# Mixer stage of a two-block network: GpSimd's work between two weight products moved to VectorE and interleaved with its convolution taps

## The diff under test

In the mixer GpSimd keeps the lower parts of halves 2 and 3 of w_in2, the loads of the gate weights, the router and its bias, and from half 16 on the lower parts and square sums of w_out2. VectorE takes over the lower parts of halves 4 to 15 (twelve), all sixteen scalings, the square sums of the norm before (`sum_both`), the finishing of X and the lower parts of the mixed LRU features, and does the first of these at fixed places between its taps. The mean and the variance products of the layer norm move up to just behind the twelfth and the thirteenth half. In the mixed features the convolution's half now comes first and the LRU's second, so w_out2's rows are no longer rolled on the host, and ScalarE's order follows. Lines of "..." mark what is cut.

```diff
@@ -924,16 +924,15 @@
                 if j == 11:
                     lru_gates()
                     convolve(0)
-                if j == 13:
                     conv_mean()
-                if j == 14:
+                if j == 12:
                     conv_variance()
 
             s0 = 2 * SLOT0[2, "w_out2"]
             for j in range(8):
                 s = s0 + j
                 wait_half(s)
-                product(s, MIX, NL, ready=(lambda k: pe.wait_ge((mix_lo, mix_loc)[k // 4], k % 4 + 1)) if j == 0 else None)
+                product(s, MIX, NL, ready=(lambda k: pe.wait_ge((mix_loc, mix_lo)[k // 4], k % 4 + 1)) if j == 0 else None)
@@ ScalarE
             conv_gate(8)
             raw(10)
+            conv_gate(10)
             raw(11)
-            conv_gate(10)
+            first_taps(2)
 
             for j in range(8):
                 t, g = j // 2, j % 2
                 act.wait_ge(gpe, j + 1)
                 act.activation((LA, LU)[g][:, t, :], ps[2 + (j % 4) // 2][:, 512 * (j % 2):512 * (j % 2) + 512],
                                ACT.Sigmoid, bias=vcol(("b_r", "b_i")[g], t)).then_inc(gact, 1)
-            first_taps(2)
             act.wait_ge(r_lam, 1)
             for t in range(4):
                 act.wait_ge(gact, 2 * t + 1)
@@ -1455,35 +1454,42 @@
             for t in range(4):
                 act.wait_ge(lth, t + 1)
                 act.activation(LA[:, t, :], LA[:, t, :], ACT.Exp, scale=lam8[:, 7, t:t + 1]).then_inc(lexp, 1)
+            for t in range(4):
+                act.wait_ge(lm2, t + 1)
+                act.activation(TH[:, t, :], TH[:, t, :], ACT.Sqrt).then_inc(lsq, 1)
             for n, t in enumerate(PE_CONV):
                 act.wait_ge(conv_p, TAPS * (n + 1))
                 act.activation(CV[:, t, :], ps[n][:, NL:2 * NL], ACT.Identity, bias=vcol("conv_b", t)).then_inc(conv_kp, 1)
-            raw(12)
-            for t in range(4):
-                act.wait_ge(lm2, t + 1)
-                act.activation(TH[:, t, :], TH[:, t, :], ACT.Sqrt).then_inc(lsq, 1)
-            raw(13)
-            lru_gelu(0)
             for t in range(4):
                 act.wait_ge(lnc, t + 1)
                 act.wait_ge(lscan, t + 1)
                 act.activation(TH[:, t, :], CV[:, t, :], ACT.Square).then_inc(lns, 1)
-            raw(14)
-            lru_gelu(1)
-            raw(15)
-            lru_gelu(2)
-            lru_gelu(3)
+            raw(12)
             act.wait_ge(lnm, 2)
             act.activation(LNR, ps[3][:, 0:NL], ACT.Sqrt, bias=epsc[:, 0:1], scale=2.0).then_inc(lnr, 1)
-            for t in range(4):
-                act.wait_ge(ylru, t + 1)
-                act.activation(in_blocks(MIX[0][:, t, :]), in_grid(LH[:, t, :]), ACT.Copy).then_inc(mix_hi, 1)
+            raw(13)
             for t in range(4):
                 act.wait_ge(lnn, t + 1)
                 act.activation(CV[:, t, :], CV[:, t, :], ACT.Silu, scale=vcol("ln_g", t), bias=vcol("ln_b", t))\
                    .then_inc(yconv, 1)
                 act.wait_ge(yconv, t + 1)
-                act.activation(in_blocks(MIX[0][:, 4 + t, :]), in_grid(CV[:, t, :]), ACT.Copy).then_inc(mix_hi, 1)
+                act.activation(in_blocks(MIX[0][:, t, :]), in_grid(CV[:, t, :]), ACT.Copy).then_inc(mix_hi, 1)
+
+            def lru_upper(t):
+
+                act.wait_ge(ylru, t + 1)
+                act.activation(in_blocks(MIX[0][:, 4 + t, :]), in_grid(LH[:, t, :]), ACT.Copy).then_inc(mix_hi, 1)
+
+            lru_gelu(0)
+            lru_gelu(1)
+            raw(14)
+            lru_upper(0)
+            lru_upper(1)
+            raw(15)
+            lru_gelu(2)
+            lru_gelu(3)
+            lru_upper(2)
+            lru_upper(3)
@@ GpSimd
-            def sum_both(m):
-
-                for x in range(2):
-                    pool.wait_ge(both_sq, 2 * m + x + 1)
-                    sq = SQP[:, 2 * x + m % 2, :]
-                    if m == 0:
-                        nc.gpsimd.tensor_copy(SUMS[:, x, :], sq).then_inc(both_sums, 1)
-                    else:
-                        pool.wait_ge(both_sums, 2 * m - 1 + x)
-                        nc.gpsimd.tensor_tensor(SUMS[:, x, :], SUMS[:, x, :], sq, ALU.add).then_inc(both_sums, 1)
...
-                            elif j % 4 >= 2:
-                                sum_both(2 * (j // 4) + j % 2)
...
-            nc.gpsimd.memset(UC[:, :, 0:TAPS - 1], 0.0)
...
-            def scale_half(i):
...
-            def finish_x(m):
-
-                pool.wait_ge(rs_kept, 2)
-                pool.wait_ge(y2_lo, 8)
-                nc.gpsimd.tensor_tensor(X[:, m, 0:NL], X[:, m, 0:NL], RS1, ALU.mult).then_inc(xr_ok, 1)
...
-            for j in range(16):
-                if j == 12:
-                    scale_half(11)
+            for j in range(2):
                 lower(s0 + j + 2)
-                if j and j != 12:
-                    scale_half(j - 1)
-                if j < 8:
-                    lo = (j % 2) * HD
-                    for g in range(2):
-                        pool.dma_start(WB[lo:lo + HD, g, j // 2, lo:lo + HD], lru_w[g, j]).then_inc(wb_in, 16)
-                if 4 <= j < 12:
-                    finish_x(j - 4)
-            scale_half(15)
+            for j in range(8):
+                lo = (j % 2) * HD
+                for g in range(2):
+                    pool.dma_start(WB[lo:lo + HD, g, j // 2, lo:lo + HD], lru_w[g, j]).then_inc(wb_in, 16)
             pool.dma_start(WR[:, :, :].rearrange("p k n -> p (k n)"), router).then_inc(r_in, 16)
             pool.dma_start(rb[:, :], router_b).then_inc(r_in, 16)
-            for t in range(4):
-                pool.wait_ge(mix_hi, t + 1)
-                nc.gpsimd.tensor_tensor(in_blocks(MIX[1][:, t, :]), in_grid(LH[:, t, :]),
-                                        in_blocks(MIX[0][:, t, :].bitcast(fp32)), ALU.subtract).then_inc(mix_lo, 1)
+            pool.wait_ge(lo_done, splits(s0 + 15))
+            for j in range(16, 18):
+                lower(s0 + j)
@@ VectorE
+            def sum_both(m):
+
+                for x in range(2):
+                    dve.wait_ge(both_sq, 2 * m + x + 1)
+                    sq = SQP[:, 2 * x + m % 2, :]
+                    if m == 0:
+                        nc.vector.tensor_copy(SUMS[:, x, :], sq).then_inc(both_sums, 1)
+                    else:
+                        dve.wait_ge(both_sums, 2 * m - 1 + x)
+                        nc.vector.tensor_tensor(SUMS[:, x, :], SUMS[:, x, :], sq, ALU.add).then_inc(both_sums, 1)
...
+                                if m:
+                                    sum_both(m - 1)
+                                if m == KD - 1:
+                                    sum_both(m)
...
+            nc.vector.memset(UC[:, :, 0:TAPS - 1], 0.0)
...
-            convolve(0, 2, TAPS)
-            convolve(1, 2, 16)
+            def lower_weights(s):
+
+                dve.wait_ge(hi_done, splits(s))
+                dve.wait_ge(lo_done, splits(s - 1))
+                nc.vector.tensor_tensor(part(1, s), raw_half(s), part(0, s).bitcast(fp32), ALU.subtract).then_inc(lo_done, 1)
+
+            def scale_half(i):
+
+                if 2 <= i < 14:
+                    lower_weights(2 * SLOT0[2, "w_in2"] + i + 2)
+                kind, t = MIX_HALVES[i]
+                dve.wait_ge(evac["A"], evacuated("A", 2 * SLOT0[2, "w_in2"] + i))
+                dve.wait_ge(rs_kept, 1)
+                half = RW[:, i % 4, :]
+                if i == 4:
+                    nc.vector.memset(XL[:, :, 0:LTAPS - 1], 0.0)
+                if kind in "gl":
+                    nc.vector.tensor_tensor(half, half, RS, ALU.mult).then_inc(scaled, 1)
+                elif kind == "x":
+                    nc.vector.tensor_tensor(in_grid(XL[:, t, LTAPS - 1:LTAPS - 1 + NL]), in_blocks(half), in_blocks(RS),
+                                            ALU.mult).then_inc(scaled, 1)
+                else:
+                    gate_half = RW[:, (i - 1) % 4, :]
+                    dve.wait_ge(sig_ok, (1, 2, 4, 3)[t])
+                    nc.vector.tensor_tensor(gate_half, gate_half, RS, ALU.mult).then_inc(scaled, 1)
+                    dve.wait_ge(scaled, SCALED["s", t])
+                    nc.vector.tensor_tensor(in_grid(UC[:, t, TAPS - 1:TAPS - 1 + NL]), in_blocks(half), in_blocks(gate_half),
+                                            ALU.mult).then_inc(scaled, 1)
+
+            scale_half(0)
+            scale_half(1)
+            convolve(0, 2, 10)
+            scale_half(2)
+            scale_half(3)
+            convolve(0, 10, 17)
+            scale_half(4)
+            convolve(0, 17, 24)
+            scale_half(5)
+            convolve(0, 24, TAPS)
+            scale_half(6)
+            convolve(1, 2, 8)
+            scale_half(7)
+            convolve(1, 8, 15)
+            scale_half(8)
+            convolve(1, 15, 20)
             short_convolution()
-            convolve(1, 16, TAPS)
+            scale_half(9)
```

(42 more changed lines are left out.)

## What the kernel has to compute

```python
h = _rmsnorm(x, g_mix[i])                      # x: output of the first block, itself a norm
z = h @ w_in[i]                                # 1024 x 2048
conv_v, conv_g, lru_x, lru_g = jnp.split(z, ...)          # 512 columns each
y_conv = _conformer_conv(conv_v, conv_g, ...)  # silu(layernorm(conv31(v * sigmoid(g))))
xr = _causal_depthwise_conv(lru_x, lru_conv_w[i], ...)    # width 4
y_lru = _rglru(xr, lru_w_r[i], ...) * jax.nn.gelu(lru_g)  # two gate products, then a linear recurrence
x = x + jnp.concatenate([y_conv, y_lru], axis=-1) @ w_out[i]
```

## Baseline

| What | Value |
|---|---|
| time, median of 3 runs | 3120.69 us |
| profiled execution: time / span | 3120.83 / 3119.0 us |
| granted TensorE clock, mean over the span | 0.967 |
| TensorE matmul busy | 2902.2 us (93%) |
| VectorE busy | 973.1 us (31%) |
| ScalarE busy | 920.4 us (30%) |
| GpSimd busy | 927.3 us (30%) |

### One profiled run, no edit

The page is one execution under the profiler, slowest core; times in us unless marked ns, Lnnn a source line. Parts: engine busy times, 40 slices in busy tenths (PEclk is TensorE's granted clock), DMA queues, the critical chain, the costliest instruction groups (busy, mean ns, idle before and its releaser), DMA issues.

```text
span 3119.0 us, 40691 instructions
## 1 busy us (share of the span) xinstructions
PE 2902.2 (93%) x16462; PEld 2172.9 (70%) x16462; DVE 973.1 (31%) x1359; ACT 920.4 (30%) x1508; POOL 927.3 (30%) x706
## 2 busy tenths in 40 slices
PE   6999889998999999899988989999958889999998
PEld 4887668887888888778767768888744744444443
DVE  2505550122211111150542132122397233232324
ACT  3226441123221122232643232223434212121231
POOL 3323222334222323343313454444772200000011
PEclk9999999999999999999999989999979889999999
DMA  5114321111112211212422222232220469999940
GB/s 204 61 69 161 107 86 61 61 61 55 54 59 69 68 56 59 67 54 77 154 75 76 82 79 95 88 108 87 83 70 30 173 280 401 409 401 409 401 195 27
DMA packets 62184, 406.49 MB, mean 130 GB/s; under 512 B 7232, under 2 KB 8656, under 8 KB 18160
## 3 DMA queue, kind: packets, MB, share of 16 engines
q1 hardware_dynamic: 57600, 393.77, 34.0%
q0 software_dynamic: 1872, 6.72, 0.6%
q10 hardware_dynamic: 2592, 4.30, 0.4%
HBM read 402.66 MB, written 2.10 MB: 130 GB/s over the span
## 4 chain that ended last, share of the span: by engine, by line
PE 77%; issue 9%; DVE 6%; POOL 4%; ACT 3%; ACTq 0%; DMA 0%; POOLq 0%; DVEq 0%
PE ps L581 44%; PE ps L1011 7%; POOL half_slots L1583 4%; PE ps L1034 4%; PE ps L740 3%; PE ps L767 3%; PE ps L721 3%; PE ps L1053 2%; PE ps L1081 2%; PE ps L977 2%; PE ps L609 2%; DVE mix_scratch L2082 1%; DVE second_block L2082 1%; PE ps L900 1%; PE ps L598 1%
## 5 line engine op out<-in xcount | busy, mean ns | idle before, releaser
L581 PE MATMUL ps<-h_parts,half_slots 128*128 128x512 f32 (+1 forms) x6240 | 1235.9, 359 | 46.1 <-POOL half_slots L1583 18.7
L581 PEld LDWEIGHTS ps<-h_parts,half_slots 128*128 128x128 f32 x6240 | 1039.1, 191 | 242.4 <-issue 42.5
L1583 POOL TENSOR_TENSOR half_slots<-ring,half_slots 128x1024 fp32r<-128x1024 f32 (+3 forms) x292 | 631.1, 2162 | 1003.3 <-ACT half_slots L1148 1003.0
L1148 ACT ACTIVATE half_slots<-ring 128x1024 fp32r<-128x1024 f32 (+3 forms) x292 | 280.1, 960 | 1295.1 <-PE ps L581 1284.3
L581 PE MATMUL ps<-hidden_parts,half_slots 128*128 128x512 f32 (+1 forms) x1584 | 305.7, 355 | 1.3 <-POOL half_slots L1583 1.3
L581 PEld LDWEIGHTS ps<-hidden_parts,half_slots 128*128 128x128 f32 x1584 | 260.8, 188 | 45.7 <-POOL half_slots L1583 2.2
L581 PE MATMUL ps<-y_parts,half_slots 128*128 128x512 f32 (+1 forms) x1152 | 230.7, 361 | 9.9 <-DVE y_parts L1944 9.7
L581 PEld LDWEIGHTS ps<-y_parts,half_slots 128*128 128x128 f32 x1152 | 194.1, 192 | 44.5 <-issue 11.7
L1011 PE MATMUL ps<-second_block,scratch 128*64 128x512 f32 x1024 | 223.3, 594 | 1.4 <-ACT scratch L1513 0.9
L1571 POOL COPY second_block<-second_block 128x512 f32<-128x512 f32 x2 | 1.3, 646 | 587.0 <-ACT second_block L1117 587.0
L1011 PEld LDWEIGHTS ps<-second_block,scratch 128*64 128x64 f32 x1024 | 74.6, 137 | 142.8 <-issue 142.8
(11 more groups left out here) (310 smaller groups left out, 2923.9 us busy)
## 6 DMA issues: line engine op xcount, KB each, us to landing
second_block<-experts SPq DMA_DIRECT2D x192, 1024.0 KB, 9.0
ring<-stream SPq DMA_DIRECT2D x146, 1024.0 KB, 4.9
ring<-stream SPq DMA_DIRECT2D x16, 768.0 KB, 4.2
ring<-stream SPq DMA_DIRECT2D x16, 640.0 KB, 3.9
ring<-stream SPq DMA_DIRECT2D x16, 512.0 KB, 3.6
first_block<-bias POOLq DMA_DIRECT2D x16, 384.0 KB, 4.6
second_block<-w_gate SPq DMA_DIRECT2D x4, 1024.0 KB, 7.9
X<-xT ACTq DMA_DIRECT2D x8, 256.0 KB, 9.3
```

What stands on the lines that cost most here:

```text
L581: last = nc.tensor.matmul(ps[s % 2][:, a:b], part(x, s)[:, k, :], parts[y][:, tile + k, a:b], start=start and k == 0 and n == 0, stop=stop ...
L1148: act.activation(part(0, s), raw_half(s), ACT.Copy).then_inc(hi_done, 1)
L1583: nc.gpsimd.tensor_tensor(part(1, s), raw_half(s), part(0, s).bitcast(fp32), ALU.subtract)\
```

## Timing with the edit

Faster: a run takes 0.76% less time than it did.

| | before | after |
|---|---|---|
| time, median (lowest to highest) of 4 runs, us | 3120.77 (3118.68 to 3121.59) | 3095.10 (3091.70 to 3102.28) |
| ratio of the times, 95% interval | | 0.9924 [0.9912, 0.9936] |
| profiled execution: span, us | 3119.0 | 3092.8 |
| gate products begin, us behind the start of the mark below | 175.67 | 153.14 |
| first w_out2 product begins, behind the mark | 252.18 | 228.62 |

A forecast was written before the change was run, and what follows sets the result against it. TensorE was taken to be held up by VectorE's slow taps: gates some 26 us earlier, about 8 us given back at the sigmoids, a few saved in mixing, so w_out2 ends about 21 us earlier; 3100 us, range 3092 to 3111.

The forecast's parts named there:

- What bounds the stage: Mixer, ahead of the gates: TensorE waits 30.70 us for VectorE's short convolution; gates were to begin some 26 us earlier, at 2311.
- The prices: VectorE's work up to the short convolution's end: 60 taps (40 us), seven lower parts (9 us), eight scalings (6 us).
- The square sums, the step that missed: Norm ahead of the mixer: sums no longer hold up the first w_in2 half, helping taps start near 2249 instead of 2257.70.
- a shorter chain of work for the first gate: Ahead of VectorE's first tap: the first gate chain shortens, helping taps start near 2249 us; no size of its own.
- What is given back: Gate sigmoids behind tile 2's first taps: about 8 us lost, so TensorE's convolution ends near 2355 us instead of 2373.
- The feared starvation: Lower parts queue behind taps and starve TensorE in every half; 12 waits of about 4 us, some 3135 us; slower 0.05.
- The sum: End of w_out2 on TensorE: about 21 us earlier, with everything behind it, expert loads included, shifting along.
- the reordered mixing: Mixed features ahead of w_out2, whose main run began at 2423.64: the new order saves a few microseconds.

## Afterwards

### Why the prediction was right, and where a step of it missed

The change moved twelve lower parts of weights and the scalings from GpSimd to VectorE, most of them between the taps of a convolution; it also moved the square sums of the norm ahead and some smaller work, and changed the order on TensorE and ScalarE. It made the kernel 25.7 us faster (3120.77 to 3095.10 us, ratio 0.9924 [0.9912, 0.9936]); 3100 us were predicted, with a range of 3092 to 3111.

The main cause is that GpSimd's operations no longer stand in the way of VectorE's taps. A tap of 128x512 starts 0.66 us behind the one before when VectorE is alone; beside GpSimd's operations it took 1.7 us and more, up to 6.8. Twenty-two products put back on GpSimd, on which nothing waits, brought the taps to 1.7 us while they ran and the kernel to 3122.0 us, as slow as before; 44 gave 3141.3 us. The new order of the work, without the move, gave 3119.1 us, nothing. With 72 fills on GpSimd, as long in all as the 22 products but reading nothing, the taps stayed at 0.75 us and the kernel at 3095.9 us. So it is the products' reads, with the arithmetic that comes with them, and not that GpSimd is busy or writes.

The Trainium skill says that it is the reads, on its page "SBUF — State Buffer", section "Who interferes with whom": a VectorE instruction with two inputs in the memory on chip contends with a GpSimd instruction that reads it, not with one that only writes. The taps read two tiles there, and the two runs agree: 1.7 us beside products, 0.75 us beside fills.

Not all of the gain is this. The places below are counted from a mark, a start on TensorE up to which both kernels run the same code. The gates begin 22.5 us earlier behind it. VectorE ends the short convolution 32.8 us earlier: 27.8 us because it needs 53.8 us instead of 81.7 us from its first tap on, and 5.0 us because the first tap starts earlier. But the gates now begin 8.4 us behind its end, after one more lower part and the twelfth half, where they had begun 1.8 us ahead of its end. From the gates to the end of w_out2 little changes in sum: 6.4 us are lost at the gate sigmoids, 7.4 us won between the convolution on TensorE and w_out2, and 2.0 us lost in w_out2.

The steps, one by one:

- **What bounds the stage.** TensorE waited 30.7 us for VectorE's short convolution ahead of the gate products; VectorE was late because of its slow taps. Right: that wait is gone. But the gates begin 22.5 us earlier behind the mark where 26 were forecast. They came at 2309.7 us where 2311 were forecast, and that this agrees is partly luck: the execution after reached the mark 5.3 us sooner, and that makes up for a first tap that gained 5.0 us where 8.7 were forecast and for a half that took longer.
- **The prices.** A tap at 0.67 us, a lower part on VectorE at 1.3 us, a scaling at 0.7 us: measured 0.66, 1.22 and 0.68 us. The twelfth half, put at 5.7 us, took 7.33 us behind a wait of 7.30 us for its lower part; from 2302 to 2310 us the granted clock is 0.75, where it was 1.00 before. GpSimd had needed 2.4 us for a lower part. VectorE took over the work and still finished 28 us sooner between its first tap and the end of the short convolution (53.8 against 81.7 us).
- **The square sums, the step that missed.** With them off GpSimd the first half of the mixer's first weight was to run sooner, and this and a shorter chain of work for the first gate were to let the taps start earlier. With the sums alone put back on GpSimd the stage took only 1.5 us more. The first product does start 5.5 us earlier with them on VectorE, but TensorE then waits 3.58 us for the last sum, and its next half takes 8.25 us instead of 5.73, so that nothing is left when the norm is spread (80.44 against 80.58 us). The taps do start 5.0 us earlier behind the mark (90.87 against 95.84 us), but the sums are not the reason: with them back on GpSimd the taps start at 91.12 us. What is left is the shorter chain: VectorE does the first scalings at once and ends them 89.4 us behind the mark, where GpSimd did them behind its lower parts and ended them at 95.0 us. That is read from the two traces; no run put these scalings back alone.
- **What is given back.** About 8 us were expected to be lost because the gate sigmoids stand behind the first taps of tile 2: TensorE's wait there was 6.54 us. So the convolution on TensorE ended 16.1 us earlier behind the mark, where 18 were forecast.
- **The feared starvation.** Twelve waits of 4 us for lower parts would have eaten the gain, with a time of some 3135 us, for which the prediction shows no working; there were three, 11.6 us in all, and the granted clock from 2250 to 2320 us was 0.90 against 0.91 before. The busy times of that stretch after (matmul, weight load, VectorE, ScalarE, GpSimd; then clock, DMA share, GB/s) show GpSimd all but idle, where it had been busy for 66.27 us:

```profile
2250.00:2320.00 70.00, 51.87 (x204) 39.83 (x202) 66.37 (x96) 30.90 (x62) 2.53 (x5) 0.90 0.22 76
```

- **The sum.** 21 us were forecast for the end of w_out2: 18 us at the end of the convolution and a few from the reordered mixing. Behind the mark the profiles give 303.95 - 282.35 = 21.6 us. That this agrees is in part luck, as 16.1 us at the convolution, 7.4 us ahead of w_out2 and a loss of 2.0 us in it add up to the same. The 7.4 us are mostly one wait: ahead of w_out2 TensorE had waited 10.68 us for GpSimd's lower parts of the mixed LRU features, and now waits 3.67 us. The profiled pair differs by 26.2 us in span because a further 5.3 us lie ahead of any changed code, and 0.7 us are lost behind w_out2.

Of these 5.3 us the trace shows only what went with them: between 1790 and 1890 us the granted clock is 0.90 in the execution before and 0.93 after. Seven profiled executions, of the kernel before, the kernel after and five variants, fall into two groups by this number. The three with 0.90 reach the mark between 2161.8 and 2162.5 us, the four with 0.93 between 2156.5 and 2156.8 us:

```profile
1790.00:1890.00 100.00, 88.90 (x358) 69.74 (x357) 31.92 (x38) 37.77 (x52) 48.41 (x26) 0.90 0.24 77
```

```profile
1790.00:1890.00 100.00, 89.07 (x368) 69.96 (x367) 32.09 (x39) 37.70 (x52) 49.53 (x26) 0.93 0.25 84
```

The columns are the same, the first row is of before and the second of after. Why one execution falls into one group stays open. Later runs of the kernel before had medians of 3119.14 us (19 runs) and 3119.02 us (11 runs); against these the gain is 24 us.

### What to carry to other kernels

Where VectorE's operations read two tiles and are slower than their own best in the same trace, look at what GpSimd does at that moment: moving its work onto VectorE can pay even though VectorE then has more to do. Here each GpSimd product of 128x496 beside the taps cost about 1 us, and a tap alone takes 0.66 us. Fills of memory on GpSimd cost the taps nothing here. And count a gain from the last place where both kernels still run the same code, or a shift ahead of it is taken for part of the gain.

### What the runs showed of the hardware that was not expected

A tap can be held up by several GpSimd operations in a row. In the kernel before one took 6.79 us, from 2278.52 to 2285.31 us, while GpSimd ran three, each close behind the one before and at about the length that it has elsewhere in this trace with VectorE idle (1.28 and 2.39 us) (GpSimd, timeline):

```profile
2279.08 1.30 POOL L1736 TENSOR_TENSOR X<-X,mix_scratch 128x512 f32<-128x512 f32 x1
2280.32 2.42 POOL L1583 TENSOR_TENSOR half_slots<-ring,half_slots 128x1024 fp32r<-128x1024 f32 x1
2282.67 1.30 POOL L1722 TENSOR_TENSOR second_block<-second_block,mix_scratch 128x512 f32<-128x512 f32 x1
```

Beside the 22 products, each of which waits for the one before it by a semaphore, taps and products took turns instead, 1.66 us a round. Whether the semaphores made the difference was not tried.

The contention is also not quite gone from the kernel after: two scalings, 0.68 us each elsewhere, took 5.32 us together while GpSimd made two lower parts of w_out2 (VectorE, then GpSimd):

```profile
2383.14 5.32 DVE L2091 TENSOR_TENSOR second_block<-second_block,mix_scratch 128x512 f32<-128x512 f32 x2 [0.65 <-ACT second_block L1384]
```

```profile
2382.78 5.13 POOL L1589 TENSOR_TENSOR half_slots<-ring,half_slots 128x1024 fp32r<-128x1024 f32 x2 [130.25 <-ACT half_slots L1147]
```
